# Layer 0 of a hybrid diffusion backbone: the latent part of x is requested behind the queries' weights, and the pooling's weights and one piece of modulation behind x

### Which function is being tuned?

```python
def _modulation(cond, w_mod, b_mod):
    return jnp.split(jax.nn.silu(cond) @ w_mod + b_mod, 6, axis=-1)

def _trunk_layer(x, mods, attend, w_in, w_pool, pool_scale, w_out, ...):
    sh1, sc1, g1, sh2, sc2, g2 = mods
    h = x * (1.0 + sc1) + sh1
    q, k, v, p = _project(h, w_in)                  # h @ w_in, columns split
    attn = attend(q, k, v)
    pool = _pool_mixer(p, w_pool, pool_scale)
    mix = jnp.concatenate([attn, pool], axis=-1) @ w_out
    x = _layer_norm(DEEPNORM_ALPHA * x + g1 * mix, ln1_g, ln1_b)
    h = x * (1.0 + sc2) + sh2
    ff = _conv_ffn(h, w_up, conv_w, conv_b, w_down)
    x = _layer_norm(DEEPNORM_ALPHA * x + g2 * ff, ln2_g, ln2_b)
    return x, k, v
# 4 layers, D_MODEL 1024; once for the prompts, once for the latents
# (rotary q and k, cached context keys beside the latent window)
```

### What was edited?

SyncE's wait ahead of x block 1 is no longer for modulation piece 1 but for `wq` to have landed. GpSimd gets two new waits in its list of requests: before it requests `wpp` of layer 0 it waits for x block 1, and before it requests modulation piece 4 of layer 0 it waits for x block 2. Whatever follows in either list (the rotary tables behind x; the cached keys and values and modulation piece 5 behind piece 4) follows in the same order. The bytes and the arithmetic are the same.

```diff
 def sync_program(e):
             for tb in range(3):
                 if tb == 1:

-                    e.wait_ge(ringsem[plan.at['mod', 0, 1]], ('mod', 0, 1))
+                    e.wait_ge(ringsem[plan.at['wq', 0]], ('wq', 0))
                 for c in (0, 4):
                     e.op.dma_start(xT[:, c:c + 4, tb * 512:(tb + 1) * 512], ...).then_inc(*xinsem[tb].up(c, 16))
...
 def load(key, i, prev):        # gpsimd_program
                     e.op.dma_start(wpool[l % 2][:], ...).then_inc(*wpsem[l % 2].up(l, 16))
+
+                if key == ('wpp', 0):
+                    e.wait_ge(S.xin1, 4)
+                elif key == ('mod', 0, 4):
+                    e.wait_ge(S.xin2, 4)
                 if prev is not None:
                     e.wait_ge(*ring_free(prev))
```

### Where does the old version spend its time?

One profiled execution on the slowest core, in us unless ns is written; L12 is line 12 of the kernel. 1 busy time (PEld: TensorE's weight loads), 2 busy tenths in 40 slices (PEclk: granted clock), 3 DMA queues, 4 the chain that ended last, 5 costly groups with the idle time before them and its releaser, 6 DMA issues.

```text
span 2414.3 us, 35826 instructions; the slowest of 8 cores (2410.6 to 2414.3 us)
## 1 busy us (share of the span) xinstructions
PE 2154.6 (89%) x12544; PEld 1021.0 (42%) x12544; DVE 1481.9 (61%) x2166; ACT 1176.4 (49%) x1554; POOL 650.6 (27%) x526
## 2 busy tenths in 40 slices
PE   1588899999988989999988989999998898999994
PEld 0244344444444434444434434444444443444441
DVE  0364777347676587626677578743767658772667
ACT  1156755115647765404574775411564767540453
POOL 1000543113230153303250053411324015430224
PEclk9799999999999999999999999999999999999997
DMA  9547255446140137535422124544613012322202
GB/s 178 124 77 117 36 88 94 73 72 106 27 78 5 18 53 123 88 62 91 78 48 36 19 36 79 95 81 70 107 27 68 15 18 36 66 48 51 37 1 105
DMA packets 35216, 158.86 MB, mean 66 GB/s; under 512 B 5600, under 2 KB 10976, under 8 KB 20192
## 3 DMA queue, kind: packets, MB, share of 16 engines
q0 software_dynamic: 23200, 140.03, 34.8%
q1 hardware_dynamic: 11840, 16.53, 2.2%
HBM read 288.18 MB, written 8.39 MB: 123 GB/s over the span
## 4 chain that ended last, share of the span: by engine, by line
PE 68%; ACT 10%; DVE 10%; issue 6%; DMA 3%; SPq 1%; POOL 1%; DVEq 0%; ACTq 0%; POOLq 0%
PE ps L619 40%; PE ps L766 7%; PE ps L805 5%; PE ps L809 5%; DVE xT L1167 3%; PE ps L727 3%; DMA xT<-x_in 2%; PE ps L696 2%; ACT U L908 2%; DVE xT L1201 2%; ACT hT L930 2%; ACT ybf L941 1%; PE ps L675 1%; ACT ysq L942 1%; PE ps L612 1%
## 5 line engine op out<-in xcount | busy, mean ns | idle before, releaser
L619 PE MATMUL ps<-hT,ring 128*128 128x512 bf16 x3168 | 715.4, 385 | 51.0 <-DVE hT L1245 24.3
L619 PEld LDWEIGHTS ps<-hT,ring 128*128 128x128 bf16 x3168 | 313.0, 99 | 442.2 <-issue 82.6
L1222 DVE SCALAR_TENSOR_TENSOR U<-ps,vecs,U 128x510 f32<-128x510 f32 (+1 forms) x352 | 355.8, 1011 | 195.2 <-ACT U L972 133.1
L564 POOL TENSOR_TENSOR U<-U 128x512 bf16<-128x512 f32 (+1 forms) x176 | 319.0, 1813 | 560.4 <-ACT U L956 504.5
L972 ACT ACTIVATE U<-ps,vecs 128x512 f32<-128x512 f32 (+1 forms) x176 | 174.3, 990 | 523.3 <-PE ps L805 364.8
L1224 DVE SCALAR_TENSOR_TENSOR U<-ps,vecs,U 128x510 f32<-128x510 f32 (+1 forms) x352 | 357.5, 1016 | 37.8 <-DVE U L1222 1.4
L766 PE MATMUL ps<-U,ring 128*128 128x512 bf16 x1536 | 366.1, 385 | 5.5 <-DVE modsT L1008 3.8
L573 POOL TENSOR_SCALAR xT<-xT,vecs 128x512 f32<-128x512 f32 x192 | 245.6, 1284 | 379.1 <-ACT hT L930 332.9
L619 PE MATMUL ps<-U,ring 128*128 128x512 bf16 x1344 | 299.6, 386 | 17.0 <-POOL U L564 17.0
L977 ACT ACTIVATE U<-ps,vecs 128x512 f32<-128x512 f32 (+1 forms) x176 | 174.1, 989 | 200.1 <-PE ps L619 131.7
L766 PEld LDWEIGHTS ps<-U,ring 128*128 128x128 bf16 x1536 | 151.5, 99 | 190.4 <-issue 14.9
(11 more groups left out here) (110 smaller groups left out, 1977.6 us busy)
## 6 DMA issues: line engine op xcount, KB each, us to landing
ring<-w_mod POOLq DMA_DIRECT2D x48, 1024.0 KB, 10.2
ring<-w_up POOLq DMA_DIRECT2D x44, 1024.0 KB, 11.3
ring<-w_dn POOLq DMA_DIRECT2D x16, 896.0 KB, 9.5
ring<-w_out POOLq DMA_DIRECT2D x8, 1024.0 KB, 14.7
ring<-w_dn POOLq DMA_DIRECT2D x8, 1024.0 KB, 10.2
xT<-x_in SPq DMA_DIRECT2D x6, 1024.0 KB, 47.7
y<-xT SPq DMA_DIRECT2D x24, 256.0 KB, 2.1
ring<-w_q POOLq DMA_DIRECT2D x4, 1024.0 KB, 16.2
```

The source lines that it names most:

```text
L564: e.op.tensor_tensor(mT[:, j if j < 14 else j - 14, c0:c0 + n], ta[:, 0:n], tg[:, 0:n], ALU.mult).then_inc(*S.gated.up((l, j, sg)))
L619: m = e.op.matmul(ps[:, 2 * s + h, :], lhs[k], rhs(k, c0 + h * 512, c0 + (h + 1) * 512), k == 0, k == len(lhs) - 1)
L1222: e.op.scalar_tensor_tensor(tv[:, :, 1:L], sv[:, :, 0:L - 1], vcol(cw), tv[:, :, 1:L], ALU.mult, ALU.add).then_inc(*S.conv.up((l, j, sg, a ...
```

### What were the times without the change?

| | |
|---|---|
| time, median of 3 runs | 2417.34 us (lowest 2416.63 us) |
| time of the profiled execution | 2415.82 us |
| its span on the slowest core | 2414.3 us |
| TensorE busy (matmul) | 2154.6 us, 89% |
| VectorE / ScalarE / GpSimd busy | 61% / 49% / 27% |
| TensorE in the chain that ended last | 68% of the span |
| DMA waits in that chain | 3% of the span, x alone 2% |
| TensorE busy in the first 60 us (slice 1 of 40) | 1 tenth |
| DMA engines busy in the first 60 us | 9 tenths |

### What was expected?

Transfers bound the first 94 us, through the landing of x blocks 1 and 2. Block 2 at 72 us plus VectorE's 5.88 us starts S at about 78.5, not 93.88: 2417 - 15 = 2402 us, range 2396 to 2411 us.

### Did it help?

New time over old: 0.9942, so faster.

The kernel after takes 2402.03 us, median of 5 runs (2401.29 to 2407.45), against 2417.34 us before: 15.3 us less, ratio 0.9942 with a 95% interval of 0.993 to 0.9953. All ratios, and the medians given with the experiments, are of fast runs alone: the chip has a second, slower state, in which one of the five runs before fell (2506.33 us; without it the medians differ by 15.0 us). The span of the slowest profiled core falls from 2414.3 to 2402.0 us; the median of the eight cores' spans falls from 2413.05 to 2398.15 us. (The profile after is of another core than the one before, core 7 instead of core 1; medians over all cores are used where the difference matters.)

The account below looks back on a forecast made before the run.

Parts of the forecast that it names:

- What bounds the stretch: First 94 us: TensorE idles 24.28 us after the projections of P until h of S, so x blocks 1 and 2 count.
- The later request of x: SyncE's queue: block 1, requested at some 47 us instead of 22.42 us, costs next to nothing, as block 0 lands at 49.7.
- The other side that the prediction named: x requests: if they do move early, the last piece, issued some 4 us later, still needs 43.31 us; end near 2421 us.
- The sum: Start of S: block 1 at 61 us, block 2 at 72, VectorE's 5.88 us, S at 78.5 instead of 93.88; gain 15 us.
- The keys' and values' weights were put at 56 us: Transfers after block 0: only wkv competes with x block 1, until about 56 us; block 1 is in by about 61 us.
- The 72 us: Landing of x block 2, the second latent block: put at 72 us, with 68 to 76 possible.
- 200 GB/s while weights are under way: Transfers between 50 and 88 us: about 200 GB/s with weights under way, 325 GB/s in the slice with x almost alone.
- a share from the second latent block: From about 61 us: wpp, the pooling's weights, starts and takes some of x block 2's share for 6 to 7 us.
- What follows later: After S starts: wpp (70 us), piece 4 (83 us), rotary tables (80 us) precede their use; the gain should reach the end.

### Why was the prediction right?

**The main cause.** The kernel gains 15.3 us (ratio 0.9942, interval 0.993 to 0.9953) because modulation pieces 4 and 5, 4.2 MB to read and not needed before the attention stage, are no longer read ahead of the end of x. Before, 9.54 MB of weights were written by the time VectorE started on the latent part of x; afterwards it was 7.23 MB, and the difference is these two pieces and the cached keys and values. GpSimd's two waits alone, with x requested as before, gave the ratio 0.9938 (0.9915 to 0.9961). Holding piece 5 alone gave 6.4 us at TensorE's start on the latent part and 0.9978 in time; holding the pooling's weights too, until all of x was in, gave 21.0 us at that start. At the 325 GB/s that all queues together read, 4.2 MB are 12.9 us, and the cached keys and values, 0.4 MB that waited too, 1.2 us: 14.1 us, where the start moved by 14.5 us.

**What bounds the stretch.** The prediction said that TensorE stands idle from the end of the prompts' projections until h of the latents is made, so that only the landing of the last x counts. That held: x was in 14.5 us earlier (87.70 to 73.16 us, medians of the cores), TensorE started on the latents 14.5 us earlier, and the spans ended 14.9 us earlier.

**The later request of x costs next to nothing.** It was put at next to nothing because the requests wait behind the prompts' block of x anyway. With that request alone moved, the kernel took 1.0 of the time of before (0.9982 to 1.0017), and x landed no later. In the kernel before, the request that came 24 us sooner had brought in only some 0.2 of the first latent block's 2.1 MB when the prompts' block was in. The other side that the prediction named, the last piece needing the same 43 us from a later issue and the kernel ending near 2421 us, is ruled out with it: issued 4 us later than before, the piece landed 2 us earlier.

**The sum.** The first latent block of x was put at 61 us and the second at 72 us, TensorE's start on the latents at 78.5 us, the gain at 15 us. Measured were 60.2 us (59.9 to 61.2 on the eight cores), 73.2 us, 79.3 us and 15.3 us in time. That the sum came so close is in part luck, for two of its terms are off by some 2 us each, in opposite directions. The keys' and values' weights were put at 56 us, where they had landed before, and landed at 53.6 us (median of the cores). The 72 us were not added up: 2.1 MB of x and 2.1 MB of the pooling's weights from 61 us on, at the prediction's 325 GB/s, would give 74 us.

**What was read wrongly on the way.** The prediction compared 200 GB/s while weights are under way with 325 GB/s where x runs almost alone. The 200 counts the weights as written in bf16; in bytes read the engines were at 325 GB/s in both stretches. And of the 200 x itself got little: from 52 to 60 us it moved at 42 GB/s, an eighth of what it moves alone, since the queues alternate by packets of 2.1 KB (x) and 6.9 KB written (weights). The sum came out all the same, because what is read ahead of the last x takes its time whichever queue goes first.

The prediction also had the pooling's weights take a share from the second latent block for 6 to 7 us from 61 us on. In fact SyncE's queue ran on alone until 63.8 us, 4 us after these weights were requested, and then crawled beside them (0.23 MB from 66 to 71 us) until 72 us. They cost x their full length all the same, because nearly all of them are written before x is in. For that reason GpSimd's two waits overlap: with only the pooling's weights held, behind the first latent block, the kernel took 0.9938 of the time of before (0.9916 to 0.9959), with only piece 4 held, behind the second, 0.9956 (0.9934 to 0.9977).

**What follows later.** That the rotary tables, the pooling's weights and piece 4 would still come before their use held: the gain at the start of the output projection of layer 0 was 14.9 us, against 14.5 us at the start on the latents.

### What carries over to other kernels?

Where the first stage waits for transfers, add up the bytes read, before any cast, that are asked for ahead of the last one needed, and divide by the rate of all queues together; whatever is needed later goes behind it. One wait at the head of a queue's later requests holds all that follow, so a second wait further down may add nothing. Here it gained nothing to delay the request of the transfer that was late; delaying its competitors gave all of the gain.

### What did the hardware show that was not expected?

- Two busy queues sent packets one for one: 163 against 164 in 8 us before, 87 against 86 in 5 us after. The queue with the smaller packets gets the smaller share: x had 42 GB/s beside weights and 326 GB/s alone.
- The small transfers of the cached keys and values hardly disturb x, which fits the same turn-taking: their packets are of some 140 bytes. With piece 5 alone held, 501 packets of GpSimd's queue (q0) passed from 70 to 80 us, and SyncE's queue (q1), which carries x, still moved 306 GB/s (packets, MB, share, core 6):

```profile
q1 hardware_dynamic: 1656, 3.06, 98.2%
q0 software_dynamic: 501, 0.07, 9.6%
```

- A request can stay without effect for some time. The pooling's weights, requested at 59.5 us while SyncE's queue was busy (only they held, behind the first latent block), sent their first packet after 63.5 us; SyncE's queue moved 1.27 MB in those 4 us. Requested at 66.3 us, when all of x was in, they sent packets within 2 us. What makes the difference is not shown.
